# A two-layer encoder trunk on one core: order of VectorE work in the split in-projection, row-form modulation sums, and identity products in the routing

**Profiler page.** One profiled execution on the slowest core, in us unless ns is written; L12 is line 12 of the kernel. 1 busy time (PEld: TensorE's weight loads), 2 busy tenths in 40 slices (PEclk: granted clock), 3 DMA queues, 4 the chain that ended last, 5 costly groups with the idle time before them and its releaser, 6 DMA issues.

```text
span 1434.3 us, 14569 instructions
## 1 busy us (share of the span) xinstructions
PE 1260.2 (88%) x4997; PEld 853.9 (60%) x4997; DVE 950.0 (66%) x1331; ACT 616.9 (43%) x792; POOL 169.5 (12%) x177
## 2 busy tenths in 40 slices
PE   2999899948999999983999999999489999999881
PEld 2566665546666666741788854467367666667430
DVE  8678876467777777613866587856577777776114
ACT  3486301335555555402422167634255555554001
POOL 6100000010000000002000047710110000000002
PEclk9999899969999999997899999999599999999996
DMA  9836674257999999883375230023679999998445
GB/s 353 325 115 239 223 287 152 95 204 296 369 365 369 364 380 378 304 313 132 125 285 177 88 118 1 1 74 130 241 295 377 375 366 368 376 367 305 146 181 190
DMA packets 79552, 353.14 MB, mean 246 GB/s; under 512 B 12632, under 2 KB 12816, under 8 KB 70544
## 3 DMA queue, kind: packets, MB, share of 16 engines
q1 hardware_dynamic: 67616, 327.28, 61.7%
q0 software_dynamic: 8352, 20.46, 4.0%
q10 hardware_dynamic: 3536, 4.79, 0.9%
HBM read 334.15 MB, written 28.31 MB: 253 GB/s over the span
## 4 chain that ended last, share of the span: by engine, by line
PE 77%; DVE 11%; DMA 5%; ACT 3%; issue 3%; POOL 1%; SPq 0%; DVEq 0%; ACTq 0%; POOLq 0%
PE ps L1861 24%; PE ps L1872 17%; PE ps L1960 9%; PE ps L1781 4%; PE ps L1852 3%; PE ps L1743 3%; PE ps L1788 2%; PE ps L1847 2%; PE ps L1748 2%; DVE scratch L1032 2%; PE ps L2004 2%; PE ps L2032 2%; PE ps L2018 2%; DMA x_res<-in_x_dram 1%; PE ps L1866 1%
## 5 line engine op out<-in xcount | busy, mean ns | idle before, releaser
L1872 PE MATMUL ps<-slab_ring,scratch 128*128 128x512 f32 x560 | 246.5, 593 | 3.4 <-ACT scratch L940 2.1
L1861 PE MATMUL ps<-slab_ring_r,gate_rows_r 128*128 128x512 f32 x512 | 202.0, 394 | 0.0
L1872 PEld LDWEIGHTS ps<-slab_ring,scratch 128*128 128x128 f32 x560 | 105.8, 190 | 124.2 <-issue 117.3
L1453 DVE TENSOR_TENSOR slab_ring_r<-slab_ring,h_t_r 128x2048 fp32r<-128x2048 f32 x64 | 143.9, 2288 | 17.1 <-ACT h_t_r L862 17.1
L1960 PE MATMUL ps<-slab_ring_r 128*128 128x512 f32 x384 | 121.8, 399 | 1.8 <-DVE h_t_r L1089 1.8
L1861 PE MATMUL ps<-h_t_r,gate_rows_r 128*128 128x512 f32 x256 | 106.1, 414 | 14.8 <-DVE scratch_r L1487 7.6
L862 ACT ACTIVATE h_t_r<-slab_ring 128x2048 fp32r<-128x2048 f32 x64 | 118.7, 1902 | 0.0
L1861 PEld LDWEIGHTS ps<-slab_ring_r,gate_rows_r 128*128 128x128 f32 x512 | 98.2, 192 | 19.2 <-issue 0.5
L891 ACT ACTIVATE scratch<-ps,mod_ab 128x128 f32<-128x128 f32 x128 | 48.2, 457 | 136.2 <-PE ps L1847 136.2
L1861 PE MATMUL ps<-h_t_r,scratch_r 128*128 128x512 f32 x256 | 102.3, 400 | 0.0
L1453 DVE TENSOR_TENSOR slab_ring_r<-slab_ring,x_norm_r 128x2048 fp32r<-128x2048 f32 x32 | 73.3, 2293 | 41.3 <-ACT x_norm_r L862 41.3
(11 more groups left out here) (329 smaller groups left out, 2225.4 us busy)
## 6 DMA issues: line engine op xcount, KB each, us to landing
slab_ring<-in_expert_w_gate_dram SPq DMA_DIRECT2D x35, 2048.0 KB, 9.6
slab_ring<-in_expert_w_up_dram SPq DMA_DIRECT2D x35, 2048.0 KB, 10.1
slab_ring<-in_expert_w_down_dram SPq DMA_DIRECT2D x35, 2048.0 KB, 9.6
mod_ring<-in_mod_w_dram SPq DMA_DIRECT2D x40, 512.0 KB, 4.7
y_rows<-scratch SPq DMA_DIRECT2D x35, 512.0 KB, 10.2
slab_ring<-in_mod_w_dram SPq DMA_DIRECT2D x32, 512.0 KB, 4.7
slab_ring<-in_mod_w_dram SPq DMA_DIRECT2D x12, 1024.0 KB, 11.4
slab_ring<-in_w_qkv_dram SPq DMA_DIRECT2D x6, 2048.0 KB, 11.9
```

The source lines that it names most:

```text
L1453: tt_(rest, w, top.bitcast(F32), ALU.subtract).then_inc(low_ready[c], 1)
L1861: ins = pe.matmul(ps[:, bank, :], x, w, start=(kt == 0 and i == 0), stop=(kt == KT - 1 and i == 2))
L1872: ins = pe.matmul(ps[:, 5 + h, :], hidT[:, f, :], w[:, 2 * f + h, :], start=(f == 0), stop=(f == FT - 1))
```

**Old kernel.**

| what | before |
|---|---|
| median of 3 runs | 1436.44 us (1435.87 to 1436.81) |
| the profiled execution: its time, its span | 1436.07 us, 1434.3 us |
| busy: PE, DVE, ACT | 1260.2, 950.0, 616.9 us |
| mean granted TensorE clock | 0.938 |
| chain that ended last | PE 77%, DVE 11%, DMA 5%, ACT 3%, issue 3% |
| 90 to 200 us (gates and in-projection): DVE busy, PE busy | 100.2 of 110, 97.8 of 110 us |
| granted clock 150:160, 160:170, 170:180, 180:190 us | 1.00, 0.66, 0.85, 0.81 |
| granted clock 290:300, 300:310, 310:320 us (routing of layer 0) | 0.50, 0.50, 0.65 |
| granted clock 1010:1020, 1020:1030, 1030:1040 us (routing of layer 1) | 0.50, 0.50, 0.81 |
| last `gb` of VectorE, start of the out-projection | 204.68, 205.47 us |

**Computes.**

```python
cs = silu(c)
for l in range(2):
    mod = cs @ mod_w[l] + mod_b[l]                      # 6 parts of 1024: shift, scale, gate, twice
    sh1, sc1, g1, sh2, sc2, g2 = split(mod, 6)
    h = rmsnorm(x, g_mix[l]) * (1 + sc1) + sh1
    y = conv_lru_mixer(h, ...) if l == 0 else dilated_attn_mixer(h, ...)
    x = x + g1 * y
    h = rmsnorm(x, g_ffn[l]) * (1 + sc2) + sh2
    x = x + g2 * grouped_moe(h, ...)                    # router, top 2 of 16, expert products

# conv_lru_mixer: z = h @ w_in (1024 x 2560): a_val, a_gb, a_gc, b_gate, b_in
# y_a = a_gb * conv(a_gc * a_val)
# xr = conv(b_in); r, i = sigmoid(xr @ wa), sigmoid(xr @ wx); a = exp(-8 r softplus(-lam))
# h_rec = scan(a, xr * i * sqrt(1 - a^2)), forward and backward; y_b = gelu(b_gate) * h_rec
# out = concat(y_a, y_b) @ w_out
```

**Change tried.**

- Modulation parts 3, 4, 6 and 7 are summed in row form (two wide products, then the diagonal picked by VectorE) instead of columns; parts 2 and 5, and those of layer 1, are as before.
- VectorE's order in the in-projection: the low part of a weight half slab is made between the two directions of the gates or before the scans, `gates_in` is cut into its two directions, and the slices of `mod_acc` are dealt between them. Partition sums of parts 3, 4, 5 follow z12, z14, z17 instead of z11, z15, z18.
- ScalarE makes the high part of slab `in 3` ahead of the square roots of j = 2 and 3 instead of behind them.
- In the out-projection the sum of part 7 moves into the third token tile, and TensorE waits for its result at the start of the fourth.
- `keep_clock(n)`: n products of the identity with itself into a bank that nobody reads, at five places of each layer's routing and one behind the first `turn_xs`: 6, 3, 19, 4, 20 and 11.

```diff
--- before.py
+++ after.py
@@ -374,7 +374,7 @@
 
     def as_rows(n):
 
-        return n >= MOD_SPLIT and n % 3 != 2
+        return n >= 2 and n % 3 != 2
 
     def acc_of(n):
 
@@ -842,11 +842,11 @@
                 link(act.activation(av[d], th[d], ACT.Exp, bias=dec[:, 0, c:c + 1], scale=dec[:, 0, c:c + 1]))
                 act.activation(th[d], th[d], ACT.Tanh, bias=dec[:, 1, c:c + 1], scale=dec[:, 1, c:c + 1]).then_inc(m_ready, 1)
             take_z(5 + 2 * j)
+            if j >= 2:
+                high_in(3, j - 2)
             for d in range(2):
                 act.wait_ge(mult_ready, 4 * j + d + 1)
                 act.activation(th[d], th[d], ACT.Sqrt, scale=0.25).then_inc(m_ready, 1)
-            if j >= 2:
-                high_in(3, j - 2)
         high_in(4, 0)
         high_in(4, 1)
 
@@ -1191,12 +1191,11 @@
             stt(x[:, 0:S - 2], u[:, 2:S], w(3), x[:, 0:S - 2], ALU.mult, ALU.add).then_inc(xr_ready, 1)
             v.wait_ge(xr_ready, j + 1)
 
-        def gates_in(j):
-            for d in range(2):
-                v.wait_ge(m_ready, 4 * j + d + 1)
-                stt(th[d], ps[:, 2 * d, :], 1.0, th[d], ALU.add, ALU.mult).then_inc(mult_ready, 1)
-                v.wait_ge(mult_ready, 4 * j + d + 1)
-                link(stt(ti[d], ti[d], 1.0, xr[j], ALU.add, ALU.mult))
+        def gate_in(j, d):
+            v.wait_ge(m_ready, 4 * j + d + 1)
+            stt(th[d], ps[:, 2 * d, :], 1.0, th[d], ALU.add, ALU.mult).then_inc(mult_ready, 1)
+            v.wait_ge(mult_ready, 4 * j + d + 1)
+            link(stt(ti[d], ti[d], 1.0, xr[j], ALU.add, ALU.mult))
 
         def gates_out(j):
             for d in range(2):
@@ -1252,47 +1251,55 @@
         conv_b(2)
         low_in(1, 1)
         conv_b(3)
-        mod_acc(2, 0, 3)
-        gates_in(0)
-        mod_acc(2, 3, 3)
+        low_in(2, 0)
+        mod_acc(2, 0, 2)
+        gate_in(0, 0)
+        mod_acc(2, 2, 2)
+        gate_in(0, 1)
+        low_in(2, 1)
+        mod_acc(2, 4, 1)
         gates_out(0)
-        low_in(2, 0)
-        mod_acc(2, 6, 2)
-        low_in(2, 1)
-        gates_in(1)
-        mod_acc(3, 0, 3)
+        mod_acc(2, 5, 3)
+        gate_in(1, 0)
+        mod_acc(3, 0, 2)
+        gate_in(1, 1)
+        mod_acc(3, 2, 1)
         gates_out(1)
         mod_take(2)
-        mod_acc(3, 3, 3)
-        gates_in(2)
-        mod_acc(3, 6, 2)
+        mod_acc(3, 3, 2)
+        gate_in(2, 0)
+        mod_acc(3, 5, 2)
+        gate_in(2, 1)
+        low_in(3, 0)
         gates_out(2)
-        low_in(3, 0)
-        mod_acc(4, 0, 3)
-        gates_in(3)
+        mod_acc(3, 7, 1)
+        mod_acc(4, 0, 1)
+        gate_in(3, 0)
+        mod_acc(4, 1, 2)
+        gate_in(3, 1)
+        low_in(3, 1)
+        gates_out(3)
         mod_acc(4, 3, 2)
-        gates_out(3)
-        low_in(3, 1)
-        mod_acc(4, 5, 3)
         mod_take(3)
         val(0)
-        mod_acc(5, 0, 3)
+        mod_acc(4, 5, 3)
         val(1)
         low_in(4, 0)
-        mod_acc(5, 3, 3)
+        mod_acc(5, 0, 3)
         val(2)
-        mod_acc(5, 6, 2)
+        mod_take(4)
+        mod_acc(5, 3, 2)
         val(3)
-        mod_take(4)
         low_in(4, 1)
+        mod_acc(5, 5, 3)
+        gb(0)
         mod_acc(6, 0, 3)
-        gb(0)
+        gb(1)
+        mod_take(5)
         mod_acc(6, 3, 3)
-        gb(1)
+        gb(2)
         mod_acc(6, 6, 2)
-        gb(2)
         gb(3)
-        mod_take(5)
 
         def residual(l, t):
 
@@ -1758,7 +1765,7 @@
                     ins = pe.matmul(ps[:, 2 * d + w, :], BD[:, (d * 2 + w) * LRU_TILES + j, :], xr[j], start=True, stop=True)
             ins.then_inc(gate_ready, 1)
 
-        reduce_after = {8: 2, 11: 3, 15: 4, 18: 5}
+        reduce_after = {8: 2, 12: 3, 14: 4, 17: 5}
         for t in range(20):
             z_tile(t)
             if t == 0:
@@ -1796,6 +1803,11 @@
             s = 2 * l + 1
             e0 = l * NE
 
+            def keep_clock(products):
+
+                for _ in range(products):
+                    pe.matmul(ps[:, 3, 0:P], ident[:, :], ident[:, :], start=True, stop=True)
+
             def logits(t):
                 if t == 0:
                     pe.wait_ge(router_shift, l + 1)
@@ -1809,6 +1821,8 @@
                 ins.then_inc(logit_ready, 1)
 
             for t in range(TT):
+                if l == 0 and t == 3:
+                    pe.wait_ge(mod_done, MOD_SPLIT)
                 project(l, t, 0, 0, 3)
                 if t:
                     turn_x(s, t - 1)
@@ -1816,14 +1830,17 @@
                 if t:
                     logits(t - 1)
                 project(l, t, 0, 6, KT)
-                if l == 0 and t == 3:
-                    pe.wait_ge(mod_done, MOD_SPLIT)
+                if l == 0 and t == 2:
+                    mod_reduce(MOD_SPLIT - 1)
                 project(l, t, 1, 0, KT)
-                if l == 0 and t in (0, 2):
-                    mod_reduce(MOD_SPLIT - 2 + t // 2)
+                if l == 0 and t == 0:
+                    mod_reduce(MOD_SPLIT - 2)
+            keep_clock(6)
             turn_x(s, TT - 1)
+            keep_clock(3)
             logits(TT - 1)
 
+            keep_clock(19)
             pe.wait_ge(hot_ready, TT * (l + 1))
             for t in range(TT):
                 for t0 in range(t + 1):
@@ -1832,10 +1849,12 @@
                 ins = pe.matmul(ps[:, 1, TT * NE:(TT + 1) * NE], ones_b[:, :], hot[:, t, :], start=(t == 0), stop=(t == TT - 1))
             ins.then_inc(rank_ready, 1)
 
+            keep_clock(4)
             pe.wait_ge(place_ready, 2 * l + 1)
             for t in range(TT):
                 ins = pe.matmul(ps[:, 2, 0:2], first_hot[:, t, :], tok_pair[:, t, :], start=(t == 0), stop=(t == TT - 1))
             ins.then_inc(slots_summed, 1)
+            keep_clock(20)
 
             pe.wait_ge(place_ready, 2 * l + 2)
             for i in range(2 * TT):
@@ -1906,6 +1925,7 @@
 
             pe.wait_ge(xs_filled[0], (NE // 2) * l * 16 + 16)
             turn_xs(0, xs_turned)
+            keep_clock(11)
             step(0, 0, 0, first=1)
             step(1, 1, 0, first=2)
             with pe.Fori(1, NE // 2 - 1) as i:
```

**Outcome.** Slower: a run takes 0.73% more time than it did.

The changed kernel took 1446.30 us (median of 4 runs, 1445.04 to 1448.02) against 1436.15 us before (median of 4): ratio 1.0073, 95% interval 1.0060 to 1.0085, slower by about 10 us. Its profiled execution took 1445.04 us with a span of 1442.8 us, 8.5 us longer than before; it was the shortest of its four, so the traces show a little less than the medians do.

What follows compares the result with a forecast made beforehand. The prediction took VectorE to bound the in-projection and half clock to slow TensorE in layer 0's routing. Its terms were 10.5 (in-projection), 0 (out-projection), -4 and -1 (routings): +5.5 us, 1442 us, range 1430 to 1449.

Steps and rivals of the forecast that it cites:

- VectorE is the limit of the in-projection: In-projection of layer 0: VectorE sets its length, busy 100.2 of 110 us from 90 to 200 us.
- slab in 3 would hold up the roots and scans of j = 2: In-projection: half slab expected at about 135.5 us, with square roots queued behind it and scans some 8 us late.
- the gates of j = 3 start only 4 us later: In-projection: ScalarE sat out most of the slab wait before as well, so these gates start about 4 us later.
- VectorE would owe 54 us from 161 us on and end near 216 us: In-projection: about 54 us of VectorE work left at 161 us, ending near 216 instead of 205 us: +10.5 us.
- the row form costs 3.3 us a part: In-projection: each row-form part adds 1.22 + 2.07 = 3.3 us of VectorE work, 6.6 us for parts 3 and 4.
- TensorE's savings are hidden: In-projection: TensorE's shorter waits for low parts and shorter column sums are hidden behind VectorE's later end.
- the out-projection comes to nothing: Out-projection: part 6 costs VectorE 3.3 us and TensorE saves about 3.7 us, counted as 0.
- TensorE's term: In-projection: shorter waits for low parts and shorter column sums on TensorE, counted as hidden behind VectorE's +10.5 us.
- give 4 us in layer 0 and 1 us in layer 1: Routing: ending half clock on TensorE saves 4 us in layer 0; layer 1, whose turns wait for a gather, 1 us.
- the two additions to VectorE's work: In-projection: scans of j = 2 some 8 us late behind the slab, and 6.6 us of row-form work.
- the in-projection's term: In-projection of layer 0: VectorE ends near 216 instead of 205 us, +10.5 us.

**Why the direction held and the size came out short.**

**The main cause.** The change made VectorE late in the in-projection of layer 0, in two ways. It put a wait for a transfer (for the first half of the fourth weight slab, `in 3`, of which ScalarE makes a rounded high part and VectorE the low part that is left) ahead of the two scans of the third LRU tile, j = 2, and it added 6.5 us of diagonal picking for the row form of modulation parts 3 and 4. With the half slab's two operations put back behind the roots and scans, these two parts summed in columns again, and the rest of the change kept, the out-projection began at 206.1 us instead of 220.75 (205.5 in the kernel before), and the kernel took 1430.2 us instead of 1446.3. Undone alone, the slab order gave 8.05 us at that point and the row form of parts 3 and 4 gave 8.24 us. The slab order alone, put into the kernel before, cost 7.0 us (1443.6 us). The row form alone was not put into the kernel before.

**That VectorE is the limit of the in-projection, by its 100.2 of 110 us busy.** Right for the changed kernel, where TensorE waited 10.08 and 6.52 us for it, but not for the kernel before. There TensorE ran without a wait from 160.77 to 204.64 us, and VectorE waited 1.28 us for TensorE's last tile ahead of its last product. The two were nearly level, and the change tipped them.

**That slab in 3 would hold up the roots and scans of j = 2.** Right. The slab was forecast to be ready at 135.5 us; ScalarE took it at 136.7 (137.15 before), as its load was issued only 0.6 us earlier than before and took 15.15 us. The scans, forecast 8 us late, were 9.8 us late.

**That ScalarE had sat out that wait before as well, so that the gates of j = 3 start only 4 us later.** This was the first term mis-sized: they started 6.1 us later (145.70 instead of 139.56 us), 1.8 us of the 2.1 us too much coming from the later scans. In the kernel before, ScalarE's wait ran while VectorE scanned; now the scans came behind the slab and behind its low part (2.3 us), and the gates of j = 3 waited for the scans.

**That VectorE would owe 54 us from 161 us on and end near 216 us.** It ended at 220.6 us. The scans of j = 3 and the product behind them were done only at 164.8 us. From the start of the gates of j = 3 to that point the trace has 19.1 us, so the forecast's own start, 139.6 + 4 = 143.6 us, gives 162.7 us: 1.7 us of the 3.8 us lay in the 161, and 2.1 us in the start. The rest took 55.8 us, 1.4 us of it a wait at the end for TensorE, whose last two tiles stood behind a sum of 3.75 us at half clock. The in-projection lost 15.3 us where 10.5 were forecast, and this is most of the error.

**That the row form costs 3.3 us a part.** The size was right (3.20 and 3.32 us), but undoing it for two parts gave 8.24 us, not 6.6, mainly because VectorE's wait for TensorE's last tile went too (1.37 us, then 0.16). The Trainium skill, "VectorE: DVE Perf Modes", section "Rules for kernel authors", says that tensor_reduce on a hot path should be expected to be the slowest VectorE operation. The trace agrees as against a product: the reduction of 128x1024 took 1.98 to 2.09 us, the product of the same size ahead of it 1.22 us. It does not as against a scan, which took 1.22 us for half the columns, more for each column than the reduction.

**That TensorE's savings are hidden, and the out-projection comes to nothing.** Right in that no saving reached the end: putting two of its sums later moved the start of the out-projection by 0.07 us, though TensorE had stood 16.6 us ahead of them. But TensorE's term was not nothing. Behind its waits the sum of part 5 ran at half clock in 3.75 us, where it had taken 1.72 us in the kernel before, and it lies on the chain that ended last. The out-projection became 0.5 us shorter.

**That the identity products (products of the identity with itself, which only keep TensorE busy) give 4 us in layer 0 and 1 us in layer 1.** Measured with them alone in the kernel before: 3.2 and 1.95 us, together near the forecast. What was missing is how little of it reached the end: that kernel was 6.3 us ahead at the second product of layer 1 and 2.7 us at its end, and took 1434.3 us against 1436.1 us before. 3.9 us went where TensorE's products behind unchanged waits ran longer at the lower clock. The changed kernel itself did not lose this: from that product on it took 386.2 us, the kernel before 386.5.

The sum was forecast at +5.5 us and came to +10.2 us: the direction and the two additions to VectorE's work stood, the in-projection's term was 4.8 us short, and 1442 us was 4.3 us under the measured 1446.3 us.

**What to carry to other kernels.**

Do not move an operation that waits for a transfer ahead of independent work in an engine's program, even when that engine idled for the same transfer before: here it cost 7.0 us. Ask what the other engines did in that idle time. Before moving work from TensorE to VectorE, see which of them the stretch's end waits for, and by how much: here VectorE waited 1.3 us for TensorE's last tile before the change; after it TensorE stood idle for 16.6 us, and putting its sums elsewhere gained nothing. Judge a change that keeps the clock up over the whole span, not at the stage it was made for.

**What the runs showed of the hardware.**

The clock behind an unchanged wait differs from kernel to kernel. From the second product of layer 1 to the end the eight traces took 386.2, 386.5, 386.7, 387.0, 388.3, 389.6, 390.0 and 390.0 us, though none changed anything there. Near the end, 32 products for overfull experts, behind the same wait of 1.86 or 1.87 us, took 14.00 us in the four shorter traces and 15.70 us in the four longer ones; the granted clock from 1370 to 1385 us was 1.00 in the kernel before and 0.89 in the same kernel with the identity products added. Both values occur with identity products and without them. The spread of 3.8 us is more than the identity products' own gain of 1.8 us, and what in each kernel decides for one or the other is not shown. The Trainium skill, "TensorE: Matmul & The Clock Gate", section "What's actually happening", says that the window in which the clock gate looks at activity runs freely, not in step with the kernel, and that the slow stretch differs from run to run. The traces are in keeping with that, but there is one trace of each kernel, so none shows two runs of the same one.

Identity products did not hold the full clock through the routing either: with them, 310 to 320 us of the changed kernel still had a granted clock of 0.66, behind a gap of 2.83 us, where the kernel before had 0.50 from 290 to 310 us, behind gaps of up to 7.18 us.
